# Two memory attentions: probabilities turned by transfers and block transposes on VectorE in place of TensorE transposes

## The diff under test

Both memory attentions take the fox attention's way. The exponentials are written to a layout by quarters of the keys, SyncE issues 16 transfers of 64 KB per head pair, between the loads of weights, which exchange the quarters, VectorE turns the 32 x 32 blocks in two instructions per pair, and TensorE reads the result for the output. TensorE's transposes and the copies of their results go. There are two score buffers. The values are stored in the order of keys that the exchange gives. In layer 0 the blocks are three row tiles apart (a mean of 4.3 before), and ScalarE copies the outputs, not VectorE. Pair 1 of layer 0 has a probability buffer of its own; the three other pairs share one.

```diff
-A_AT = [divmod(16 + 39 * i // 9, KT) for i in range(10)]
+A_AT = [divmod(16 + 3 * i, KT) for i in range(8)]
+A_TURNED = ((4, 6), (6, 2))
+A_OUT = ((5, 2), (6, 5))
 B_AT = [(3 + i, 4) for i in range(8)]
 B_AT += [divmod(11 * KT + 40 * p // 3 + q, KT) for p in range(MT) for q in (0, 3, 6, 10)]
-B_LATE = 7
+B_TURNED = {6: 0, 11: 1}
+B_OUT = {7: 0, 12: 1}
+TK = TM // NQ
...
+        def mem_probs(n):
+
+            return prob_m[1 if n == 1 else 0]
...
-        att_m0 = mem_attention("m0", qm0, mem_kv0, vm0, [pt0], lambda p: (o_down, p + 1), spaced)
-        att_m1 = mem_attention("m1", qm1, mem_kv1, vm1, pt1, lambda p: (o_down, 2 + p + 1), spaced)
+        att_m0 = mem_attention("m0", qm0, mem_kv0, vm0, pt_m[0], lambda p: (o_down, p + 1), paired)
+        att_m1 = mem_attention("m1", qm1, mem_kv1, vm1, pt_m[1], lambda p: (o_down, 2 + p + 1), paired)
...
+            def exchange_mem(a, p):
+
+                n = a.p0 + p
+                sp.wait_ge(at_p, 2 * (a.i0 + QT * (p + 1)))
+                if n:
+                    sp.wait_ge(turned_m, 2 * n)
+                swap = swap_m[attentions.index(a)]
+                for c in range(NQ):
+                    for q in range(NQ):
+                        sp.dma_start(swap[Q * c:Q * c + Q, q, :, :],
+                                     mem_probs(n)[Q * q:Q * q + Q, c, :, :]).then_inc(swap_m_in, 16)
...
+            loaded = 2 * SLOTS
+            for p, ahead in enumerate((U_GLU + 10, U_GLU + 12)):
+                for u in range(loaded, ahead):
+                    weights(u)
+                loaded = ahead
+                exchange_mem(att_m0, p)
...
+            for p, ahead in enumerate((U_B + 14, U_B + 18)):
+                for u in range(loaded, ahead):
+                    weights(u)
+                loaded = ahead
+                exchange_mem(att_m1, p)
...
             def exponentials(a, i):
...
+                pair, qt = a.p0 + i // QT, i % QT
+                if qt == 0 and pair >= 2:
+                    act.wait_ge(swap_m_in, 16 * NQ * NQ * pair)
                 if b >= 2:
-                    act.wait_ge(at_t, 2 * (b - 1))
+                    act.wait_ge(at_inv, b - 1)
                 for e in range(2):
                     n = 2 * (b % 2) + e
-                    A(prob[b % 2][:, e, 0:nk], a.s[b % len(a.s)][:, e, 0:nk], ACT.Exp, bias=nmax[:, n:n + 1],
-                      accum_out=rsum[:, n:n + 1]).then_inc(at_exp, 1)
-
-            def odd_down(a, i):
...
+                    A(mem_probs(pair)[:, :, 2 * qt + e, :],
+                      a.s[b % len(a.s)][:, e, 0:nk].rearrange("p (c k) -> p c k", k=TK), ACT.Exp,
+                      bias=nmax[:, n:n + 1], accum_out=rsum[:, n:n + 1]).then_inc(at_exp, 1)
...
-            def even_down(a, i):
...
+            def turned_mem(a, p):
+
+                n, layer = a.p0 + p, attentions.index(a)
+                dve.wait_ge(swap_m_in, 16 * NQ * NQ * (n + 1))
+                if n:
+                    dve.wait_ge(at_o, 2 * n)
+                for part in range(2):
+                    rows = slice(2 * part, 2 * part + 2)
+                    V.transpose(pt_m[layer][:, rows, :, :].rearrange("p a m k -> p (a m k)"),
+                                swap_m[layer][:, rows, :, :].rearrange("p a m k -> p (a m k)")).then_inc(turned_m, 1)
...
-            def transposes(a, i):
-                b = a.i0 + i
-                for e in range(2):
-                    pe.wait_ge(at_p, 2 * b + e + 1)
-                    if b:
-                        pe.wait_ge(at_pt_odd if e else at_pt_even, b)
-                    for k in range(keys_of(a, i % QT) // P):
-                        last = nc.tensor.transpose(a.t[e][:, k * P:(k + 1) * P],
-                                                   prob[b % 2][:, e, k * P:(k + 1) * P], ident)
-                    last.then_inc(at_t, 1)
-
             def output(a, p):
                 n = a.p0 + p
-                pe.wait_ge(at_pt_even, a.i0 + QT * (p + 1))
-                pe.wait_ge(at_pt_odd, a.i0 + QT * (p + 1))
...
+                pe.wait_ge(turned_m, 2 * n + 2)
...
                 for k in range(nt):
-                    q0 = k * P if a.causal else 0
                     for e in range(2):
-                        last = MM(a.o[n % len(a.o)][half(e), q0:T], a.v_of(2 * p + e, k), pt_of(a, p)[e][:, k, q0:T],
-                                  start=(k == 0), stop=(k == nt - 1))
+                        pt = a.pt[:].rearrange("p a (q e) k -> p e q a k", e=2)[:, e, :, :, k * Q:(k + 1) * Q]
+                        last = MM(a.o[0][half(e), :], a.v_of(2 * p + e, k), pt, start=(k == 0), stop=(k == nt - 1))
```

More of the change, by code:

```diff
@@ L173, in two_blocks @@
         t_v = put("t_v", [P, T], f32, fs_at + 3 * (T + 8) * 4)
-        prob = [put(f"prob{i}", [P, 2, T], f32, fs_at + i * 2 * T * 4) for i in range(2)]
+        prob_m = [put("prob_m0", [P, NQ, 2 * QT, TK], f32, fs_at)]
         sq = [t_g, t_v]
@@ L230, in two_blocks @@
         take = region()
+        swap_m = [put("swap_m0", [P, NQ, 2 * QT, TK], f32, take.at())]
         memx = take("memx", [P, KT, TM])
@@ L235, in two_blocks @@
         glu = take("glu", [P, MT, T + CW - 1])
+        prob_m.append(put("prob_m1", [P, NQ, 2 * QT, TK], f32, take.at() + 2 * T * 4))
         conv = take("conv", [P, MT, T])
@@ L243, in two_blocks @@
         pt0_at = take.at()
-        pt0 = [take(f"pt0_{i}", [P, 2, T]) for i in range(2)]
+        pt_m = [take("pt_m0", [P, NQ, 2 * QT, TK])]
         part = [put(f"part{i}", [P, T], f32, pt0_at + i * T * 4) for i in range(NQ)]
@@ L258, in two_blocks @@
         pt1_at = take.at()
-        pt1 = [[take(f"pt1_{n}_{i}", [P, QT, T]) for i in range(2)] for n in range(2)]
+        take("fox_probs", [P, 4 * QT, T])
         fl = [take(f"fl{i}", [P, T]) for i in range(4)]
@@ L264, in two_blocks @@
         assert pt1_at + 32 * NQ * CAUSAL <= take.at()
+        swap_m.append(put("swap_m1", [P, NQ, 2 * QT, TK], f32, pt1_at + 8 * NQ * CAUSAL))
+        pt_m.append(put("pt_m1", [P, NQ, 2 * QT, TK], f32, pt1_at + 16 * NQ * CAUSAL))
         gates = take("gates", [P, T], f32r)
@@ L324, in two_blocks @@
         tight = ([two_banks[0], two_banks[2]], bank[6:8], bank[2:4])
-        spaced = ([two_banks[1]], bank[4:6], bank[6:7])
         paired = ([two_banks[1], two_banks[2]], (), bank[6:7])
@@ L408, in two_blocks @@
         at_p = sem("at_p")
-        at_t = sem("at_t")
-        at_pt_even = sem("at_pt_even")
-        at_pt_odd = sem("at_pt_odd")
+        swap_m_in = sem("swap_m_in")
+        turned_m = sem("turned_m")
         at_o = sem("at_o")
@@ L460, in attention @@
             a.name, a.heads, a.causal, a.keys, a.gates, a.tile0 = name, heads, causal, keys, gates, tile0
-            a.pts = pt
+            a.pt = pt
             a.q_of, a.k_of, a.v_of = q_of, k_of, v_of
@@ L468, in attention @@
             return a
-        def pt_of(a, p):
-            return a.pts[(a.p0 + p) % len(a.pts)]
         def causal_at(e, qt):
@@ L497, in two_blocks @@
             lambda h, nk: kf[half(h), h // 2, 0:nk],
-            lambda h, kt: vf[:, kt, h * HD:(h + 1) * HD], pt1, T, gates, 0,
+            lambda h, kt: vf[:, kt, h * HD:(h + 1) * HD], None, T, gates, 0,
             lambda p: (o_down, 4 + p + 1) if p < MT - 2 else (split_lo, KT * SP_YF + 2 + p + 1), paired)
@@ L504, in two_blocks @@
             lambda h, nk: qk[half(h), 4, 0:nk],
-            lambda h, kt: vtok[:, kt, HD * (h % 2):HD * (h % 2) + HD], [], T, None, AT,
+            lambda h, kt: vtok[:, kt, HD * (h % 2):HD * (h % 2) + HD], None, T, None, AT,
             lambda p, l=l: (yb_ok, AT * l + p + 1), paired) for l in range(2)]
@@ L544, in two_blocks @@
         B_BLOCKS = att_m1.n + att_f.n
-        def mem_pair(i):
-            return {B_LATE: 0, B_LATE + 3: 1}.get(i)
         def fox_pair(i, after):
@@ L561, in b_steps @@
             return [i for i, at in enumerate(B_AT) if at == (j, k)]
-        def pair_ended(s):
-            return (s - 5) // QT if s >= 5 and (s - 5) % QT == 0 else None
         NORMS = [("mem", KT, D, RMS_EPS), ("x", KT, D, RMS_EPS), ("ln", MT, MIX, LN_EPS), ("f0", KT, D, RMS_EPS),
@@ L639, in exchange_fox @@
                     sp.wait_ge(turned_f, 2 * p)
+                else:
+                    sp.wait_ge(at_o, 2 * att_f.p0)
                 for c in groups:
@@ L643, in exchange_fox @@
                                      prob_f[p % 2][Q * a:Q * a + Q, c, :]).then_inc(swap_f_in, 16)
-            loaded = (U_B + 12 + 2 * SLOTS - 1) // SLOTS * SLOTS
-            weight_groups(2, loaded // SLOTS)
+            def exchange_mem(a, p):
[14 more added lines that the diff above has]
+                exchange_mem(att_m0, p)
+            while loaded % SLOTS:
+                weights(loaded)
+                loaded += 1
+            first, loaded = loaded, (U_B + 14) // SLOTS * SLOTS
+            weight_groups(first // SLOTS, loaded // SLOTS)
+            for p, ahead in enumerate((U_B + 14, U_B + 18)):
[3 more added lines that the diff above has]
```

(123 more changed lines are left out.)

## What the kernel has to compute

```python
def memory_attention(q, mem_k, mem_v):
    b, s, _ = q.shape
    qh = q.reshape(b, s, N_MEM_HEADS, HEAD_DIM)
    kh = mem_k.reshape(b, -1, N_MEM_HEADS, HEAD_DIM)
    vh = mem_v.reshape(b, -1, N_MEM_HEADS, HEAD_DIM)
    logits = jnp.einsum("bshd,bmhd->bhsm", qh, kh).astype(jnp.float32) * (HEAD_DIM ** -0.5)
    p = jax.nn.softmax(logits, axis=-1).astype(vh.dtype)
    o = jnp.einsum("bhsm,bmhd->bshd", p, vh)
    return o.reshape(b, s, MEM_WIDTH)
...
    for l in range(DEPTH):
        h = rmsnorm(x, g_mix[l])
        mem_k, mem_v = jnp.split(mem_n @ w_mem_kv[l], 2, axis=-1)
        if l < N_A:
            ...
            mix = conformer_conv(u, b_glu[l], w_dw_a[l], b_dw_a[l], ln_g[l], ln_b[l])
        else:
            ...
            mix = forgetting_attention(q, k_sh, v_sh, cum_logf).reshape(bsz, seq, MIX_WIDTH)
        mem_o = memory_attention(q_mem, mem_k, mem_v)
        x = x + jnp.concatenate([mix, mem_o], axis=-1) @ w_out[l]
        x = x + conv_ffn(rmsnorm(x, g_ffn[l]), w_up[l], w_dw_f[l], b_dw_f[l], w_down[l])
```

## Baseline

| | |
|---|---|
| time, median of 3 (lowest to highest) | 1619.95 us (1619.63 to 1620.65) |
| profiled execution, span | 1618.5 us |
| TensorE matmul busy | 1585.6 us (98%) |
| VectorE / ScalarE / GpSimd busy | 900.6 / 722.2 / 714.2 us |
| granted TensorE clock | full in all of 40 slices |
| four transposes in a row (L2184), in the chain of waits | 0.59 us |
| memory attention of layer 0 | about 47 to 97 us |
| memory attention of layer 1 | about 609 to 671 us |
| a 64 KB transfer of the attentions, issue to landing | 2.0 us (median) |

### Profiler output for the unedited kernel

The page is one execution under the profiler, slowest core; times in us unless marked ns, Lnnn a source line. Parts: engine busy times, 40 slices in busy tenths (PEclk is TensorE's granted clock), DMA queues, the critical chain, the costliest instruction groups (busy, mean ns, idle before and its releaser), DMA issues.

```text
span 1618.5 us, 23394 instructions
## 1 busy us (share of the span) xinstructions
PE 1585.6 (98%) x8332; PEld 1256.6 (78%) x8332; DVE 900.6 (56%) x1463; ACT 722.2 (45%) x1131; POOL 714.2 (44%) x406
## 2 busy tenths in 40 slices
PE   8899999999999999999999999999999999999998
PEld 7556688888888887666788888888887777888776
DVE  7787545554541123556466676621176864687765
ACT  6433544444432224544355555533335653445542
POOL 4433244344444444544344444444444543335531
PEclk9999999999999999999999999999999999999999
DMA  7211132332333332255322333233331553224541
GB/s 255 72 53 53 53 110 87 103 104 91 91 112 109 100 106 69 86 137 140 95 92 86 96 104 100 85 127 96 123 112 48 163 148 124 98 80 114 158 144 52
DMA packets 57580, 168.87 MB, mean 104 GB/s; under 512 B 10272, under 2 KB 10400, under 8 KB 57504
## 3 DMA queue, kind: packets, MB, share of 16 engines
q1 hardware_dynamic: 55968, 163.53, 33.1%
q10 hardware_dynamic: 1536, 4.33, 0.9%
HBM read 141.08 MB, written 2.10 MB: 88 GB/s over the span
## 4 chain that ended last, share of the span: by engine, by line
PE 79%; DVE 10%; issue 4%; SPq 3%; ACT 3%; POOL 1%; DMA 0%; DVEq 0%; ACTq 0%; POOLq 0%
PE banks L1977 22%; PE banks L1979 22%; PE banks L1978 22%; PE banks L2023 2%; PE banks L2024 2%; PE banks L2025 2%; SPq L666 2%; PE banks L2254 1%; PE banks L2582 1%; SPq L642 1%; PE banks L2169 1%; DVE roped L1767 1%; DVE chain L1560 1%; DVE qk L1768 1%; ACT prob_c L843 1%
## 5 line engine op out<-in xcount | busy, mean ns | idle before, releaser
L690 POOL TENSOR_TENSOR w_lo<-raw,w_hi 128x1024 fp32r<-128x1024 f32 x252 | 610.9, 2433 | 687.5 <-ACT w_hi L776 687.2
L1977 PE MATMUL banks<-xs_hi,w_hi 128*128 128x512 f32 (+2 forms) x1488 | 589.8, 396 | 5.1 <-DVE xs_lo L1622 1.6
L1979 PE MATMUL banks<-xs_hi,w_lo 128*128 128x512 f32 (+2 forms) x1488 | 576.4, 387 | 0.0
L1978 PE MATMUL banks<-xs_lo,w_hi 128*128 128x512 f32 (+2 forms) x1488 | 575.8, 387 | 0.0
L776 ACT ACTIVATE w_hi<-raw 128x1024 fp32r<-128x1024 f32 x255 | 263.7, 1052 | 234.9 <-PE banks L1979 196.5
L1977 PEld LDWEIGHTS banks<-xs_hi,w_hi 128*128 128x128 f32 x1488 | 279.5, 188 | 79.4 <-issue 22.8
L1979 PEld LDWEIGHTS banks<-xs_hi,w_lo 128*128 128x128 f32 x1488 | 279.4, 188 | 57.7
L1978 PEld LDWEIGHTS banks<-xs_lo,w_hi 128*128 128x128 f32 x1488 | 279.9, 188 | 52.4 <-issue 0.5
L1977 PE MATMUL banks<-hid_hi,w_hi 128*128 128x512 f32 x352 | 136.9, 389 | 0.0
L1979 PE MATMUL banks<-hid_hi,w_lo 128*128 128x512 f32 x352 | 136.9, 389 | 0.0
L1978 PE MATMUL banks<-hid_lo,w_hi 128*128 128x512 f32 x352 | 136.9, 389 | 0.0
(11 more groups left out here) (276 smaller groups left out, 1966.3 us busy)
## 6 DMA issues: line engine op xcount, KB each, us to landing
raw<-wstream SPq DMA_DIRECT2D x255, 512.0 KB, 3.6
swap_c<-prob_c SPq DMA_DIRECT2D x256, 64.0 KB, 2.0
swap_f<-prob_f SPq DMA_DIRECT2D x88, 80.0 KB, 2.1
x<-xT SPq DMA_DIRECT2D x4, 512.0 KB, 9.6
out<-pt SPq DMA_DIRECT2D x8, 256.0 KB, 2.1
memx<-memT SPq DMA_DIRECT2D x4, 256.0 KB, 5.0
ws_sb<-wsT ACTq DMA_DIRECT2D x2, 512.0 KB, 4.2
rope_sb<-rope ACTq DMA_DIRECT2D x2, 512.0 KB, 6.3
```

The source lines that it names most:

```text
L690: nc.gpsimd.tensor_tensor(w_lo[s][:].rearrange("p k c -> p (k c)"), raw[s][:], w_hi[s][:].rearrange("p k c -> p (k c)").bitcast(f32), SUB) ...
L1977: MM(dst, w_hi[slot][:, k, :], hi, start=start, stop=False)
L1978: MM(dst, w_hi[slot][:, k, :], lo, start=False, stop=False)
L1979: return MM(dst, w_lo[slot][:, k, :], hi, start=False, stop=stop)
```

## On the chip

The edit cost 1.2% of the run time.

The changed kernel takes 1639.15 us (median of 4; 1638.57 to 1640.21) against 1619.86 us for the kernel before in the same runs: a ratio of 1.0118, 95% interval 1.0105 to 1.0130. It is slower by 19.3 us, outside the predicted range.

What follows compares the result with a forecast made beforehand. VectorE's convolution was taken to set the pace in layer 0, and TensorE to be almost never idle in layer 1. Layer 0 at -5 and layer 1 at +5 us gave no measurable change: 1619 us, range 1611 to 1627.

Steps and rivals of the forecast that it cites:

- 64 transposes would give 9.4 us of TensorE time: Both memory attentions: four transposes in a row take 0.59 us of the chain of waits, 9.4 us in all, 4.7 per layer.
- layer 0 would gain 5 us: Memory attention of layer 0: fewer TensorE transposes and less TensorE idling together put it at -5 us.
- VectorE's own trade is nearly even: Layer 0: VectorE loses eight copies and gains four block transposes of 1222 ns each.
- more from a second score buffer: Layer 0: the second score buffer should fill part of the 7 us in which TensorE idles.
- The forecast's own way of ending slower: Layer 0: exchanges also arrive late on VectorE's busy queue, its gain vanishes, time 1625 us; chance of slower 0.35.
- the shared probability buffer in layer 1 would stall TensorE for 7.5 us: Layer 1: block 4's exponentials wait for the first pair's exchange, the next unit's tiles stand behind them; TensorE loses about 7.5 us.
- the second pair's output might wait 2 us: Layer 1: the second pair's exchange ends barely before its block transposes are due; its output may wait 2 us.
- layer 1, forecast at +5 us: Memory attention of layer 1: -4.7 for the transposes, +7.5 for the shared buffer, +2 for the output, about +5 us.

## Looking back

### Why the prediction was wrong

The main cause of the 19.3 us: TensorE now stops for late turns of whole head pairs and for one shared probability buffer, in stretches of 8.3, 4.0, 7.9 and 2.6 us, where its longest wait in these two parts of the program was 1.7 us before. After each of them its clock runs at half for a while. Over the two layers TensorE's idle time grew by 18.7 us; its busy time did not fall with the 64 transposes but grew by 0.8 us, since the slow matmuls took up what the transposes gave. That the transposes had kept TensorE in step with the slower chain of VectorE and ScalarE fits these rows, but no run tested it alone. Nor was it tried alone what the closer blocks of layer 0 (three row tiles apart, a mean of 4.3 before) and the copies moved to ScalarE do.

- **That 64 transposes would give 9.4 us of TensorE time: the mechanism is right, the size is too large in layer 1, and the saving does not show in the end.** In layer 1 the next matmul starts 0.41 us after four transposes have started, not 0.59, so the eight blocks give 3.3 us, not 4.7 (the kernel before):

```profile
658.85 0.66 PE L2184 MATMUL banks<-cst,prob 128*128 128x128 f32 x4
659.26 0.47 PE L1977 MATMUL banks<-xs_hi,w_hi 128*128 128x512 f32 x1
```

TensorE's busy time stayed at 1586 us, since the output's 32 matmuls went from 7.7 to 12.5 us at the lower clock, and other matmuls behind the stalls too.
- **That layer 0 would gain 5 us: wrong, it lost 7.3 us. This is the step that failed.** The prediction says itself that VectorE sets the pace there and that VectorE's own trade is nearly even, and still counts TensorE's 4.7 us as a gain in full, with more from a second score buffer. It has no term for TensorE running ahead to the first output and stopping there. TensorE's waits for ScalarE's exponentials in front of scores hardly changed (4.0 us before, 3.6 after). From 75 to 85 us VectorE was busy for 9.11 of 10 us, and TensorE stood still for 8.25 us at the first output, with most of a unit undone that VectorE then needed in turn. With the two outputs moved five and two row tiles back the kernel gained 2.2 us, and 3.4 us on top of a separate buffer in layer 1. The forecast's own way of ending slower had named late exchanges for layer 0; VectorE did not wait for a transfer there in the changed kernel (its idle time before the eight block transposes is 0.0 us). It was late by its own queue, by far for the first pair and just so for the second: once the outputs stood later, VectorE waited 1.4 us for the second pair's transfers. Turning a pair earlier in VectorE's order was not tried.
- **That the shared probability buffer in layer 1 would stall TensorE for 7.5 us: right, to 0.4 us.** The trace has 7.86 us before unit 8 (0.40 before the change). With a buffer of its own for the second pair, and the exchange left as it was, the wait is 0.40 us again and the kernel takes 1631.2 instead of 1639.2 us: this one reuse costs 8 us.
- **That the second pair's output might wait 2 us: right, 2.6 us.** A wait of 1.4 us for the fox attention's gates, for which the sum had no term, came with it: VectorE ended the gates at 677.7 us and TensorE's scores started at 677.9. VectorE had turned the first pair (2.37 us) ahead of the gates; that this made them late was not tested.
- **That these waits cost their own length: wrong; the sum put the clock at nothing.** Behind all four stretches the granted clock fell to half: eight output matmuls took 3.68 us twice and 3.19 us behind the shortest stop, instead of 1.94, and nine matmuls of 512 columns 0.63 instead of 0.39 us. With added matmuls that only kept TensorE busy in the stretches, and no wait taken away, the granted clock was 0.999 of full and the kernel took 1633.5 us: the clock is 5.7 us of the loss (7.6 us between profiled executions, about 4.2 of them in layer 0). The Trainium skill's "TensorE: Matmul & The Clock Gate", "Part 1", says that the clock gate halves the clock after TensorE has been idle, and these rows agree. So layer 1, forecast at +5 us, lost 12.2: by estimate from the start times, -3.3 for the transposes, 7.5, 2.6 and 1.4 for the three stops and about 3.7 for the slow matmuls behind them.

The sum by landmarks is 7.3 us in layer 0, of which the clock is about 4.2, and 12.2 us in layer 1, of which the shared buffer is 8 to 9 with the clock behind it. The parts overlap, since a removed wait takes its slow matmuls along, so they are not added. With a separate buffer for layer 1's second pair and layer 0's outputs moved back, the kernel still took 1627.9 us, 7.4 us more than before (ratio 1.0048, 1.0031 to 1.0065). There TensorE still waits 4.9 and 4.8 us in layer 0 and 1.7 and 2.6 us in layer 1. Filling three of these four waits with added matmuls did not win back the clock's part (1627.4 us); in the profiled execution the second filling was shorter than the wait, and TensorE idled another 3.8 us there. Whether any placement of the exchanges makes the change pay was not tried.

### What to carry to other kernels

Where another engine sets the pace, work removed from the busiest engine is no gain by itself: ask where the freed engine will stop next, and what lies undone behind that stop. Follow each buffer's reuse to the landing of the transfer that empties it, counting issue time (here 10 us for 16 issues), before counting any gain. Price a long TensorE wait above its length: here stops of 2.6 us and more were followed by slow matmuls, waits of 1.7 us and less were not.

### What the runs showed of the hardware that was not expected

- TensorE's waits of 1.04 us and less between 50 and 75 us left the granted clock at 1.00, and so did a wait of 1.70 us at 62 us in the kernel before. After stops of 8.25, 3.97, 7.86 and 2.60 us it fell to half (1.2 of 2.4 GHz): behind the third, matmuls of 512 columns took 0.63 us until 657.8 us, 4.4 us after work had come back at 653.39 us.
- A float32 matmul of 384 columns without transposition ran as two instructions, one started every 0.326 us (48 in 15.65 us). A 128-column float32 transpose ran as one.
- A VectorE instruction of 0.74 us took 2.88 us beside a GpSimd instruction of 2.40 us that had started 0.07 us before it (in the kernel before, 2.72 us beside one of 2.36 us that had started 0.19 us before).
